# Four modulation rows moved beside the first round and made in 32-column strips, and a weight split moved ahead of the gate

## The chip, the cores and the metric

The kernel runs on one core of a Trainium2 chip. The metric is the device time of that core in microseconds (us), the median of several executions.

## What is computed

One layer of a decoder trunk for 2048 tokens of 1024 channels, all in float32.

```python
c_act = silu(c)
mod = (c_act @ w_mod + b_mod)[:, None, :]          # w_mod is 1024 x 6144
sh1, sc1, g1, sh2, sc2, g2 = split(mod, 6)
u = x * (1.0 + sc1) + sh1
mix = token_mixers(u, w_in, w_out, ...)            # u @ w_in: 2688 columns, four head groups
x = layer_norm(ALPHA * x + (1.0 + g1) * mix)
u = x * (1.0 + sc2) + sh2
ffn = moe_ffn(u, w_router, w13, w2, ws13, ws2)     # 64 experts, 8 of them for each token, and one shared
x = layer_norm(ALPHA * x + (1.0 + g2) * ffn)
```

Only `sh1` and `sc1` are needed before the first projection; `g1`, `sh2` and `sc2` are first read at the end of a round's output projection, and `g2` in the expert stage.

## The kernel before

The program has four parts with a barrier of all engines between them; the order of every engine's instructions is written out by hand, and semaphores tie the engines together.

**Setup** (lines 219 to 384). SyncE loads `w_mod` in 12 pieces of 2 MB (1024 rows by 512 columns) into two buffers, `wm`, each once PE is through with the piece before the last. PE multiplies each piece `j` by `crep`, the activated conditioning vector repeated in 128 columns, so that the result stands in all 128 partitions (8 matmuls, line 343, key `("mod", j)`). DVE adds the bias rows `brow` (line 377), and 1 where a factor is wanted (line 380). Two pieces make a row of 1024: rows 0 and 1 (`sh1`, `1 + sc1`), then `g1p1`, `sh2r`, `sc2p1`, `g2p1`. After piece 6 PE turns rows 0 and 1 into columns (line 351). ACT loads six bias rows at the start, then, after piece 3, the router, LoRA, gate and norm parameters, and after piece 10 `w_out` (4 MB). SyncE then loads `ut`, the first 512 tokens (2 MB), and `wb[0]`, the first block of `w_in` (1.5 MB), which lie where the two `wm` buffers were.

**Mix** (lines 387 to 1308), four rounds of 512 tokens. A round projects the tokens on 21 tiles of 128 columns; tile `n` takes 8 matmuls (line 508, `("proj", n)`) into bank `n % 4`, and three tiles share a block `g` of `w_in`, which SyncE loads one block ahead into `wb[g % 2]` (line 434). ACT takes most tiles out of PSUM (`evac`). DVE mixes, among others: 22, then 34, then 6 taps of a 31-tap convolution (lines 1065, 1067); between the first two groups a chain of reciprocals and products that ends in `"rkk"` (lines 1076 to 1089). PE waits for `"rkk"` after tile 15 (line 532) and makes `("bonus", ct)` (line 535). Behind tile 20 comes the chunked state recurrence, then the output projection with `wout`.

**Expert stage** (lines 1400 to 1843). Blocks of 128 rows: 16 of the shared expert, then those of the 64 experts. For block `b` PE runs `up` (24 matmuls of 512 columns, line 1485; it waits for `w13_low`), turns the rows of block `b + 2` (line 1464), runs `down` of block `b - 1` (12 matmuls, line 1503; it waits for `w2_low`) and turns the hidden block (`turn_h`, line 1472; it waits for `hm_ready`). Float32 products are made of high and low parts: ACT makes the high part of each weight (lines 1556, 1562), DVE the low part (lines 1675, 1685). An expert's `w13` is split in two halves: the first (`SPLIT_A`) during the first block of the expert before it, the second (`SPLIT_B`) during that expert's second block, or during the first if it has one alone. Here is the order on ACT; DVE has the same with `times_up` in the place of `gate`:

```python
next_turn(b, j, SPLIT_A, w13_loaded, h_ready, split13, HALVES[0])
gate(b, q)                       # waits for up(b), then Silu
next_turn(b, j, SPLIT_B, w13_loaded, h_ready, split13, HALVES[1])
copy_x(b + 2, q)
next_turn(b - 1, j - 1, SPLIT_B, w2_loaded, y_ready, split2)
```

DVE also scales the result of `down` into one of two buffers `yo` (line 1731), which it may only overwrite when POOL's scatter-add (line 1805) of two blocks earlier has landed (`yo_free`).

**Final** (lines 1848 to 1943): the last norm and the stores.

Of the kernel before, what the change touches and what calls it, by code (L numbers as in the profile page):

```python
# [91 lines left out]
def build(nc, t):  # L92
# [20 lines left out]

    def stage(tag):
        return [Count(h, tag) for h in handles]
# [106 lines left out]
    wm = [cut(DC, 512) for _ in range(2)]  # L222
    crep = cut(DC, P)
    taken[0] = 0
# [3 lines left out]
    brow = [flat(x) for x in (*tmp[0:5], yd)]  # L228
    listpat = kr[0:NE + 1, :, :, :, :].rearrange("p a b c d -> p (a b c d)").bitcast(I32)
    with nc.Block() as block:  # L230
        @block.gpsimd
        def _(pool):
            do = stepper(pool, PO)
            for a, v in ((ones, 1.0), (ident, 0.0), (maskf, 1.0), (levm, 0.0), (blk1, 0.0), (scan_keep, 1.0), (wri, 0.0),
                         (hid, 0.0), (xb, 0.0), (pd, 0.0), (pc, 0.0), (hlast, 0.0), (state, 0.0), (cum_sel, 0.0), (eye2, 0.0)):
                do(pool.memset(a[tuple([slice(None)] * len(a.shape))], v), ("set", a.name), wait=False)
            for j, v in enumerate((LN_EPS, 1e-12, GN_EPS, 1.0)):
# [24 lines left out]
            do(pool.iota(tok_id[:, :], pattern=[[P, SEQ // P]], base=0, channel_multiplier=1))  # L262

            lp = listpat.rearrange("p (b n c) -> p b n c", n=P, c=2)
            do(pool.memset(lp[:, :, :, 1], 0))
            do(pool.iota(lp[:, :, :, 0], pattern=[[0, CAP // P // 2], [1, P]], base=SEQ, channel_multiplier=0), "list")

        @block.sync
        def _(sp):  # L270
            sp.dma_start(small[:, 0:DC], t["c"].rearrange("a (p c) -> p (a c)", c=DC)).then_inc(XL.sem, 16)
            w = t["w_mod"].rearrange("(p c) n -> p c n", c=DC)
            for j in range(MC):
                if j >= 2:
                    need(sp, PE, ("mod", j - 2))
                c = (WE, WO)[j % 2]
                sp.dma_start(wm[j % 2], w[:, :, j * 512:(j + 1) * 512]).then_inc(c.sem, c.mark(j, 16))
                if j == MC // 2:
                    need(sp, PO, "list")
                    lv = LISTS.rearrange("(e h n) c -> e h (n c)", h=2, n=CAP // 2)  # L280
                    for h in range(2):
                        sp.dma_start(lv[:, h, :], listpat).then_inc(ST.sem, 16)
                    z = flat(hid)[:, 0:D]
                    sp.dma_start(U2[SEQ:SEQ + P, :], z).then_inc(ST.sem, 16)
                    sp.dma_start(YACC[SEQ:SEQ + P, :], z).then_inc(ST.sem, 16)

            need(sp, PE, ("mod", MC - 2))
            sp.dma_start(ut, t["xt"][:, :, 0:TB]).then_inc(SL.sem, 16)
            need(sp, PE, ("mod", MC - 1))
            sp.dma_start(wb[0], t["w_in"][:, 0]).then_inc(SL.sem, 16)  # L290
            sp.wait_ge(ST.sem, 64)
# [4 lines left out]
        def _(act):  # L296
# [8 lines left out]
            for r in range(6):  # L305
                act.dma_start(brow[r], t["b_mod"][0, r * D:(r + 1) * D].partition_broadcast(P)).then_inc(R0.sem, 16)
# [6 lines left out]
            do(act.activation(small[:, 16:18], small[:, 16:18], ACT.Exp, scale=-1.0), "ylam")  # L313
            def load(dst, src):
                act.dma_start(dst, src).then_inc(PL.sem, 16)
                PL.mark("all", 16)
            need(act, PE, ("mod", 3))
            load(wrt[:, :, :], t["w_router"].rearrange("(p c) n -> p c n", c=DC))
            load(lora[:, :], t["lora"])
            need(act, PO, ("set", "wri"))  # L320
            for g, nme in enumerate(("w_rg", "w_ig")):
                for h in range(4):
                    o = 64 * (h % 2)
                    load(wri[o:o + 64, g, h // 2, o:o + 64], t[nme][h])
            load(ln1g[:, :], t["ln1_g"][0, :].partition_broadcast(P))
# [3 lines left out]
            need(act, PE, ("mod", MC - 2))  # L329
            act.dma_start(wout[:, :, :], t["w_out"].rearrange("(t p) n -> p t n", p=P)).then_inc(wout_loaded, 16)  # L330
            act.wait_ge(PL.sem, PL.n)
# [3 lines left out]
        def _(pe):  # L335
            need(pe, AC, ("crep", DC - 1))
            for j in range(MC):
                c = (WE, WO)[j % 2]
                need(pe, c, j)
                if j >= 4:  # L340
                    need(pe, DV, ("mod", j - 4))
# [3 lines left out]
                if j == 6:  # L345

                    need(pe, DV, ("row", 1))
                    for r in range(2):
                        v = rows[r][0:1, :].rearrange("p (n c) -> p n c", c=DC)
                        for k in range(DC):  # L350
                            mm = pe.matmul(bank[5][:, r * DC + k:r * DC + k + 1], v[:, :, k], ones[0:1, 0:1], start=True, stop=True)
                    mm.then_inc(PE.sem, PE.mark("cols"))

        @block.vector
        def _(dve):
# [17 lines left out]
            dve.wait_ge(R0.sem, 6 * 16)  # L373
            for j in range(MC):
# [3 lines left out]
                if j % 2:  # L378
                    if r in (1, 2, 4, 5):
                        do(dve.tensor_scalar(rows[r], rows[r], 1.0, None, ALU.add), ("row", r))  # L380
# [27 lines left out]
    mask_u = maskf[:, :].bitcast(U32)  # L408
    EVEN = lambda n: WE if n % 2 == 0 else WO
# [15 lines left out]
    with nc.Block() as block:  # L425
        @block.sync
        def _(sp):
            for it in range(NTB):
                Count.round = it

                for g in range(1 if it == 0 else 2, NGRP):
                    if g >= 2:
                        need(sp, PE, ("proj", GRP * (g - 1) - 1))
                    sp.dma_start(wb[g % 2], t["w_in"][:, g]).then_inc(EVEN(g).sem, EVEN(g).mark(g, 16))

# [22 lines left out]
        def _(pe):  # L458
            for it in range(NTB):
# [33 lines left out]
                for n in range(NPT):  # L493
# [16 lines left out]
                    mark(mm, ("proj", n))  # L510
                    if it and n == 0:
# [6 lines left out]
                    if n == 8:  # L518

# [11 lines left out]
                    if n == 15:  # L531
                        need(pe, DV, "rkk")
# [9 lines left out]
                need(pe, DV, "bonus")  # L542
# [212 lines left out]
        def _(act):  # L755
            do = stepper(act, AC)
            for it in range(NTB):
# [43 lines left out]

                for n in range(7):
                    evac(n)
                    if it and n == 0:
# [23 lines left out]
                evac(11)  # L828
                evac(12)

                need(act, DV, "csx")
                v = lambda a: flat(a).rearrange("p (a b) -> p a b", b=P)
# [18 lines left out]
                evac(17)  # L851
                evac(18)

# [85 lines left out]
        def _(dve):  # L939
            do = stepper(dve, DV)  # L940
            for it in range(NTB):
# [71 lines left out]

                if it == 0:
                    modulate(0)
                else:
# [18 lines left out]
                def gate_a(n):  # L1035
                    need(dve, PE, ("proj", n))
                    need(dve, AC, ("evac", n - 1))
                    do(dve.tensor_tensor(hid[:, (n - 8) // 2, HALO_A:], bank[n % 4][:, :], ya[:, (n - 8) // 2, :], ALU.mult), ("evac", n), wait=False)
                gate_a(8)
# [30 lines left out]

                need(dve, DV, ("evac", 10))
# [21 lines left out]
                for ct in range(2):  # L1093
                    need(dve, PE, ("bonus", ct))
                    do(dve.tensor_tensor(tmp[1][:, ct, :], bank[6 + ct][:, :], pc[:, 4 + ct, 1:1 + TB], ALU.mult), "bonus", wait=False)
# [10 lines left out]
                for ct in range(2):  # L1106
# [3 lines left out]
                    do(dve.tensor_tensor(x, bank[(19 + ct) % 4][:, :], x, ALU.mult), ("evac", 19 + ct))  # L1110
                need(dve, AC, ("evac", 16))
# [288 lines left out]
    with nc.Block() as block:  # L1400
# [150 lines left out]
        def _(act):  # L1551
# [66 lines left out]
        def _(dve):  # L1618
# [99 lines left out]
            def step(b, q, j):  # L1718
# [3 lines left out]
                next_turn(b, j, SPLIT_A, split13, HALVES[0])  # L1722
                times_up(b, q)
                next_turn(b, j, SPLIT_B, split13, HALVES[1])
# [256 lines left out]
```

## Time and profile before

| | us |
|---|---|
| median of 3 runs | 3390.63 (3385.35 to 3394.78) |
| the profiled execution | 3381.62 |
| its span, first to last instruction | 3379.8 |
| busy: PE | 3031.4 (90%) |
| busy: DVE | 2085.4 (62%) |
| busy: ACT | 1034.4 (31%) |
| busy: POOL | 977.1 (29%) |
| setup, until the first projection matmul | 139.2 |
| expert stage, 177 blocks | 1547 to 3285 |

The page lists for each engine the time it was busy. Busy time is an average over stages with different limits, so the stages that the change touches are read apart: the timeline of an engine (start, length, what it did, and in brackets how long it stood idle before and what ended that), the waits (who waited for whom), and windows (busy time, granted TensorE clock as a share of 2.4 GHz, DMA share and GB/s of a stretch).

### The profile page before, as it was taken

To read this page: it belongs to the slowest core of one execution; us is meant where nothing else is said; L and a number is where in the kernel's file an instruction comes from.
4 is the path that set the end of the run, shared out by engine and by line. 5 is a ranking of instruction groups with operands and counts; after the bars stand their busy time and mean duration, and the time that the engine had idled before them with its cause. 6 is when DMAs were issued, how large, how long until landed. Compare 5 with 4: busy or idle time off the path is not lost. (4 is left out here: it accounts for less than half of the span.)

```text
span 3379.8 us, 60445 instructions
## 1 busy us (share of the span) xinstructions
PE 3031.4 (90%) x17404; PEld 2184.5 (65%) x17405; DVE 2085.4 (62%) x3378; ACT 1034.4 (31%) x1710; POOL 977.1 (29%) x1346
## 2 busy tenths in 40 slices
PE   7798999899989998937999999999999999999980
PEld 3345754565466546626888878887777788878770
DVE  1158577857776786664456566666666566565647
ACT  0022222222222222212233343344444344343421
POOL 2001103111211211032343433334444434434443
PEclk9898999999989998968999999999999999999995
DMA  8510212022102210115678788788888788787865
GB/s 305 205 72 4 88 70 75 1 89 79 65 1 89 88 56 2 39 38 181 176 196 238 192 247 232 215 240 247 246 251 256 223 251 232 205 256 219 249 137 211
DMA packets 111487, 529.54 MB, mean 157 GB/s; under 512 B 15316, under 2 KB 15444, under 8 KB 90762
## 3 DMA queue, kind: packets, MB, share of 16 engines
q1 hardware_dynamic: 52076, 330.34, 27.2%
q0 software_dynamic: 55888, 188.58, 24.1%
q10 hardware_dynamic: 3408, 9.00, 0.8%
q8 instruction: 82, 1.34, 0.2%
q14 instruction: 33, 0.27, 0.0%
HBM read 408.19 MB, written 119.69 MB: 156 GB/s over the span
## 5 line engine op out<-in xcount | busy, mean ns | idle before, releaser
L1485 PE MATMUL bank<-w_high,xt_high 128*128 (+1 forms) x1416 | 569.0, 402 | 43.0 <-DVE w_low L1675 41.8
L508 PE MATMUL bank<-arena 128*128 128x512 f32 x1344 | 587.4, 596 | 15.8 <-DVE arena L947 15.8
L1485 PE MATMUL bank<-w_high,xt_low 128*128 (+1 forms) x1416 | 557.1, 393 | 0.0
L1485 PE MATMUL bank<-w_low,xt_high 128*128 (+1 forms) x1416 | 555.3, 392 | 0.0
L508 PEld LDWEIGHTS bank<-arena 128*128 128x128 f32 x1344 | 254.2, 191 | 329.5 <-issue 309.0
L1675 DVE TENSOR_TENSOR w_low<-raw,w_high (+1 forms) x260 | 306.4, 1220 | 113.8 <-ACT w_high L1556 113.3
L1485 PEld LDWEIGHTS bank<-w_high,xt_high 128*128 128x128 f32 x1416 | 268.7, 190 | 100.1 <-issue 49.0
L1805 POOL DMA_INDIRECT y_acc<-yo,sidx x176 | 300.1, 1705 | 81.4 <-POOL sidx L1803 79.6
L1556 ACT ACTIVATE w_high<-raw (+1 forms) x260 | 261.1, 1053 | 167.5 <-issue 93.5
L1731 DVE SCALAR_TENSOR_TENSOR yo<-bank,list_w,g2p 128x512 f32<-128x512 f32 x320 | 224.9, 744 | 138.7 <-POOLq L1820 69.8
L1503 PE MATMUL bank<-w_high,ht_high 128*128 (+1 forms) x704 | 291.1, 414 | 20.6 <-DVE w_low L1685 20.6
L1485 PEld LDWEIGHTS bank<-w_high,xt_low 128*128 128x128 f32 x1416 | 266.5, 188 | 56.6
L1485 PEld LDWEIGHTS bank<-w_low,xt_high 128*128 128x128 f32 x1416 | 267.4, 189 | 51.8
L1588 ACT ACTIVATE hm<-bank 128x256 f32<-128x256 f32 x177 | 67.8, 383 | 728.8 <-PE bank L1485 728.8
L1709 DVE TENSOR_TENSOR hm<-hm,bank 128x256 f32<-128x256 f32 x177 | 74.2, 419 | 346.3 <-ACT hm L1588 346.2
L1503 PE MATMUL bank<-w_high,ht_low 128*128 (+1 forms) x704 | 278.9, 396 | 0.0
L1503 PE MATMUL bank<-w_low,ht_high 128*128 (+1 forms) x704 | 276.5, 393 | 0.0
L1693 DVE TENSOR_TENSOR xt_low<-bank,xt_high 128x512 fp32r<-128x512 f32 x358 | 230.3, 685 | 71.2 <-ACT xt_high L1569 71.2
L1777 POOL COPY sidx<-list_tok 128x1 int32 x160 | 51.2, 320 | 653.8 <-DMA y_acc<-yo,sidx 649.3
L1569 ACT ACTIVATE xt_high<-bank 128x512 fp32r<-128x512 f32 x358 | 193.3, 591 | 64.0 <-PE bank L1464 63.0
L1464 PEld LDWEIGHTS bank<-ident,xg 128*128 128x128 f32 x1432 | 188.9, 192 | 26.2 <-issue 6.6
L1783 POOL DMA_INDIRECT xg<-u_rows,gidx x167 | 183.0, 1096 | 76.6 <-POOL gidx L1781 73.1
(410 smaller groups left out, 4589.8 us busy)
## 6 DMA issues: line engine op xcount, KB each, us to landing
raw<-in_w SPq DMA_DIRECT2D x65, 2048.0 KB, 10.0
raw<-in_w SPq DMA_DIRECT2D x65, 1024.0 KB, 5.5
arena<-in_w_in SPq DMA_DIRECT2D x28, 1536.0 KB, 6.5
arena<-in_w_mod SPq DMA_DIRECT2D x12, 2048.0 KB, 9.7
arena<-in_xt SPq DMA_DIRECT2D x4, 2048.0 KB, 12.1
factors<-in_x SPq DMA_DIRECT2D x16, 512.0 KB, 13.3
u_rows<-tmp SPq DMA_DIRECT2D x16, 512.0 KB
y_acc<-tmp SPq DMA_DIRECT2D x16, 512.0 KB, 2.6
```

The lines of the kernel that those rows point to most:

```text
L508: mm = pe.matmul(bank[n % 4][:, :], wb[g % 2][:, c, (n % GRP) * P:(n % GRP + 1) * P], ut[:, c, :], start=(c == 0), stop=(c == DC - 1))
L1464: mm = pe.transpose(bank[k // 4][:, (k % 4) * P:(k % 4 + 1) * P], v[:, :, k], ident[:, :])
L1485: mm = pe.matmul(bank[2 + q][:, :], xt_p[q][xp][:, k, :], w13p[wp][:, bass.ds(par * DC + k, 1), :].rearrange("p a n -> p (a n)"), start=(k ...
L1503: mm = pe.matmul(bank[5 + h][:, :], ht_p[q][xp][:, k * P:(k + 1) * P], w2p[wp][:, bass.ds(par * 2 + k, 1), h * 512:(h + 1) * 512].rearrang ...
L1556: act.activation(w13p[0][:, bass.ds(par * DC + k * w, w), :].rearrange("p a n -> p (a n)"), raw13[:, bass.ds(par, 1), k * w * 512:(k + 1) ...
L1569: act.activation(xt_p[q][0][:, 4 * h:4 * h + 4, :].rearrange("p a b -> p (a b)"), bank[h][:, :], ACT.Copy).then_inc(xt_high, 1)
L1675: low = dve.tensor_tensor(w13p[1][:, at, :].rearrange("p a n -> p (a n)"), raw13[:, bass.ds(par, 1), k * w * 512:(k + 1) * w * 512].rearra ...
L1693: dve.tensor_tensor(xt_p[q][1][:, 4 * h:4 * h + 4, :].rearrange("p a b -> p (a b)"), bank[h][:, :], xt_p[q][0][:, 4 * h:4 * h + 4, :].rear ...
L1709: dve.tensor_tensor(hm[q][:, :], hm[q][:, :], bank[2 + q][:, DE:2 * DE], ALU.mult).then_inc(hm_ready, 1)
L1731: dve.scalar_tensor_tensor(out=yo[1 - q][:, c], in0=bank[5 + half][:, :], scalar=scale, in1=g2p1[:, c], op0=ALU.mult, op1=ALU.mult).then_i ...
L1783: pool.indirect_dma_start(out=xg[q][:, :], out_offset=None, in_=U2[:, :], in_offset=bass.IndirectOffsetOnAxis(ap=gidx[q][:, 0:1], axis=0)) ...
L1805: pool.indirect_dma_start(out=YACC[:, :], out_offset=bass.IndirectOffsetOnAxis(ap=sidx[q][:, 0:1], axis=0), in_=yo[q][:, :], in_offset=Non ...
```

## The change

In the setup only pieces 0 to 3 of `w_mod` are multiplied (`EARLY = 4`), with two bias rows. Rows 0 and 1 are turned into columns right behind them. `ut` is loaded after piece 2, `wb[0]` after piece 3. Pieces 4 and 5 are then loaded into the two halves of the `wout` buffer, and the fills of the expert lists come behind them on SyncE's queue. ACT issues its 17 parameter loads after piece 1 (among them the four other bias rows, straight into `g1p1` to `g2p1`), and nothing of these is waited for before the barrier.

In the first round PE makes pieces 4 to 11 between projection tiles. A piece is 8 matmuls of 128 rows by 32 columns, four at a time in the four 32-column strips of the array, two into each (strip `q` sums over chunks `2q` and `2q + 1`). ACT copies the bank of four partial sums out, and one more matmul of 512 columns with `sel4` (ones in rows 0, 32, 64, 96) adds the strips and repeats the sum in all partitions. DVE adds that to the bias row. The two tables say after which tile each piece's strips and its sum come. SyncE loads pieces 6 to 9 behind block 2 of `w_in` and 10, 11 behind block 4, and `w_out` last.

```diff
-            for r in range(6):
+            for r in range(2):
                 act.dma_start(brow[r], t["b_mod"][0, r * D:(r + 1) * D].partition_broadcast(P)).then_inc(R0.sem, 16)
...
-            need(act, PE, ("mod", 3))
-            load(wrt[:, :, :], t["w_router"].rearrange("(p c) n -> p c n", c=DC))
+            need(act, PE, ("mod", 1))
             load(lora[:, :], t["lora"])
...
+    MOD_AFTER = {4: 2, 5: 3, 6: 4, 7: 5, 8: 10, 9: 11, 10: 17, 11: 18}
+    SUM_AFTER = {4: 3, 5: 4, 6: 5, 7: 6, 8: 12, 9: 12, 10: 19, 11: 19}
...
                     sp.dma_start(wb[g % 2], t["w_in"][:, g]).then_inc(EVEN(g).sem, EVEN(g).mark(g, 16))
+                    if it == 0 and g in (2, 4):
+                        for j in range(6, 10) if g == 2 else (10, 11):
+                            need(sp, PE, ("modp", j - 2))
+                            sp.dma_start(wm_late[j % 2], w_mod[:, :, j * 512:(j + 1) * 512]).then_inc(mod_loaded[j % 2], 16)
+                if it == 0:
+                    need(sp, PE, ("modp", MC - 1))
+                    sp.dma_start(wout[:, :, :], t["w_out"].rearrange("(t p) n -> p t n", p=P)).then_inc(wout_loaded, 16)
...
+                    for j in range(EARLY, MC):
+                        if it == 0 and n == SUM_AFTER[j]:
+                            need(pe, AC, ("quarters", j))
+                            mark(pe.matmul(bank[6 + j % 2][:, :], sel4, quarters(j), start=True, stop=True), ("mod", j))
+                        if it == 0 and n == MOD_AFTER[j]:
+                            pe.wait_ge(mod_loaded[j % 2], 16 * (j // 2 - 1))
+                            if j >= EARLY + 2:
+                                need(pe, DV, ("mod", j - 2))
...
+                            for i in range(2):
+                                for q in range(4):
+                                    mm = pe.matmul(bank[6 + j % 2][32 * q:32 * q + 32, :], crep[:, 2 * q + i, 0:32], wm_late[j % 2][:, 2 * q + i, :],
+                                                   start=(i == 0), stop=(i == 1))
+                            mark(mm, ("modp", j))
...
+                def rows_mod(js):
+                    for j in js:
+                        r, o = j // 2, (j % 2) * 512
+                        need(dve, PE, ("mod", j))
+                        row = rows[r][:, o:o + 512]
+                        do(dve.scalar_tensor_tensor(out=row, in0=bank[6 + j % 2][:, :], scalar=0.0 if r == 3 else 1.0, in1=row,
+                                                    op0=ALU.add, op1=ALU.add), ("mod", j), wait=False)
```

DVE runs `rows_mod` for pieces 4 to 7 behind the modulation of `ut`, for 8 and 9 between the scan and the first taps, and for 10 and 11 behind tile 20. In the expert stage one pair of lines changes places on ACT and its counterpart on DVE, for every block:

```diff
                 next_turn(b, j, SPLIT_A, w13_loaded, h_ready, split13, HALVES[0])
+                next_turn(b, j, SPLIT_B, w13_loaded, h_ready, split13, HALVES[1])
                 gate(b, q)
-                next_turn(b, j, SPLIT_B, w13_loaded, h_ready, split13, HALVES[1])
                 copy_x(b + 2, q)
```

**PE, first round, projection tiles 2 to 8.** A row of 8 matmuls into bank 0 to 3 is a tile. Before, tiles 2 to 8 stand alone (line 508):

```order
L508 MATMUL bank2<-arena 128x512 x8
L508 MATMUL bank3<-arena 128x512 x8
L508 MATMUL bank0<-arena 128x512 x8
L508 MATMUL bank1<-arena 128x512 x8
L508 MATMUL bank2<-arena 128x512 x8
L508 MATMUL bank3<-arena 128x512 x8
L508 MATMUL bank0<-arena 128x512 x8
```

In the change, the first of them (line numbers of the changed kernel: 532 a tile, 549 the strips of a piece, 538 its sum):

```order
L532 MATMUL bank2<-arena 128x512 x8
L549 MATMUL bank6<-wout,arena 32x512 x8
L532 MATMUL bank3<-arena 128x512 x8
L538 MATMUL bank6<-yd,arena 128x512
L549 MATMUL bank7<-wout,arena 32x512 x8
L532 MATMUL bank0<-arena 128x512 x8
L538 MATMUL bank7<-yd,arena 128x512
L549 MATMUL bank6<-wout,arena 32x512 x8
L532 MATMUL bank1<-arena 128x512 x8
```

Behind tile 2 stand the strips of piece 4, behind tile 3 its sum and the strips of piece 5, and so on.

**DVE, first round, from the scan's last two products to the reciprocals.** Before:

```order
L1049 TENSOR_TENSOR tmp3<-tmp2 128x1024
L1050 TENSOR_TENSOR tmp0<-tmp3,tmp0 128x1024
L1065 TENSOR_SCALAR ya<-hid,cv 128x512 x2
L1067 SCALAR_TENSOR_TENSOR ya<-hid,cv,ya 128x512 x20
L1076 RECIPROCAL tmp6<-tmp6 128x512 x2
L1077 TENSOR_TENSOR tmp4<-tmp4,tmp6 128x1024
```

In the change (1127 and 1128 are the products of 1049 and 1050, 1143 and 1145 the taps, 1085 `rows_mod`):

```order
L1127 TENSOR_TENSOR tmp3<-tmp2 128x1024
L1128 TENSOR_TENSOR tmp0<-tmp3,tmp0 128x1024
L1085 SCALAR_TENSOR_TENSOR sc2p1<-bank6,sc2p1 128x512
L1085 SCALAR_TENSOR_TENSOR sc2p1<-bank7,sc2p1 128x512
L1143 TENSOR_SCALAR ya<-hid,cv 128x512 x2
L1145 SCALAR_TENSOR_TENSOR ya<-hid,cv,ya 128x512 x20
L1156 RECIPROCAL tmp6<-tmp6 128x512 x2
```

The two additions for pieces 8 and 9, which need the sums behind tile 12, stand ahead of all 22 taps.

## Rows read from the trace of the kernel before

**Rows 1.** The page's head: span.

```profile
span 3379.8 us, 60445 instructions
```

**Rows 2.** Waits of PE, expert stage, 1546 to 3290 us: total us, times, longest.

```profile
PE bank L1485 <- DVE w_low L1675: 41.8, 29, 2.5
PE bank L1503 <- DVE w_low L1685: 20.6, 15, 1.8
```

**Rows 3.** Timeline of PE, setup: start us, us, instructions, count, idle before them.

```profile
24.42 7.13 PE L343 MATMUL bank<-arena 128*128 128x512 f32 x16 [1.09 <-DMA arena<-in_w_mod]
...
40.34 7.13 PE L343 MATMUL bank<-arena 128*128 128x512 f32 x16 [1.10 <-DMA arena<-in_w_mod]
...
74.80 7.76 PE L351 MATMUL bank<-ones,factors 1*128 1x1 f32 x32
...
139.23 61.26 PE L508 MATMUL bank<-arena 128*128 128x512 f32 x136 [15.79 <-DVE arena L947]
```

**Rows 4.** DMA issues, 114 to 124 us: form, count, KB each, median us to landing.

```profile
arena<-in_w_in SPq DMA_DIRECT2D x1, 1536.0 KB, 14.3
```

**Rows 5.** Windows; the last three columns: granted clock, DMA share, GB/s.

```profile
114.50:137.70 23.20, 7.15 (x17) 2.96 (x16) 2.41 (x5) 0.00 (x0) 0.00 (x0) 0.78 0.92 347
...
138.60:144.50 5.90, 5.27 (x6) 2.19 (x7) 3.74 (x8) 0.00 (x0) 0.00 (x0) 0.50 0.74 267
...
144.50:149.00 4.50, 4.50 (x12) 2.11 (x11) 0.00 (x0) 0.00 (x0) 0.00 (x0) 1.00 0.01 3
```

**Rows 6.** Timeline of PE, first round, products in parts of the array.

```profile
302.73 0.69 PE L574 MATMUL bank<-factors 64*64 64x64 f32 x32 [0.36 <-ACT arena L865]
...
346.00 1.96 PE L656 MATMUL bank<-arena 128*64 128x128 f32 x16
...
350.30 0.66 PE L687 MATMUL bank<-arena 128*64 128x128 f32 x8
```

**Rows 7.** Timeline of DVE and PE, first round, tile 12 to the recurrence.

```profile
225.49 1.00 DVE L1065 TENSOR_SCALAR ya<-hid,cv 128x512 f32<-128x512 f32 x2
...
233.33 1.88 PE L530 MATMUL bank<-tmp,blk 128*128 128x512 f32 x4
...
240.78 6.74 DVE L1076 RECIPROCAL tmp<-tmp 128x512 f32<-128x512 f32 x2 [1.03 <-ACT tmp L842]
...
256.84 0.75 DVE L1089 SCALAR_TENSOR_TENSOR tmp<-pc,cv 128x512 f32<-128x512 f32 x1
...
257.64 1.98 PE L535 MATMUL bank<-tmp,blk 128*128 128x512 f32 x4 [1.83 <-DVE tmp L1089]
...
258.88 1.48 DVE L1095 TENSOR_TENSOR tmp<-bank,pc 128x512 f32<-128x512 f32 x2
...
312.68 1.04 PE L592 MATMUL bank<-factors 64*128 64x128 f32 x3 [6.61 <-DVE arena L1168]
```

**Rows 8.** Timeline of ACT, DVE and PE, second block of a two-block expert.

```profile
2167.78 0.38 ACT L1588 ACTIVATE hm<-bank 128x256 f32<-128x256 f32 x1 [5.11 <-PE bank L1485]
...
2169.03 2.01 ACT L1556 ACTIVATE w_high<-raw  x2 [0.87 <-issue]
...
2168.20 0.42 DVE L1709 TENSOR_TENSOR hm<-hm,bank 128x256 f32<-128x256 f32 x1 [3.78 <-ACT hm L1588]
...
2170.44 2.36 DVE L1675 TENSOR_TENSOR w_low<-raw,w_high  x2 [1.82 <-ACT w_high L1556]
...
2171.24 0.39 PE L1472 MATMUL bank<-ident,hm 128*128 128x128 f32 x2
...
2173.12 0.49 PE L1485 MATMUL bank<-w_high,xt_high 128*128 x1 [1.49 <-DVE w_low L1675]
```

**Rows 9.** Windows of two two-block experts.

```profile
2008.40:2028.90 20.50, 18.99 (x93) 15.84 (x93) 13.59 (x19) 9.36 (x15) 7.27 (x12) 1.00 0.86 252
...
2399.20:2420.00 20.80, 19.06 (x96) 15.92 (x94) 13.62 (x18) 9.63 (x15) 10.04 (x12) 1.00 0.79 242
```

**Rows 10.** Timeline of DVE in the second of them.

```profile
2403.28 1.41 DVE L1731 SCALAR_TENSOR_TENSOR yo<-bank,list_w,g2p 128x512 f32<-128x512 f32 x2 [4.86 <-POOLq L1820]
```

More of the change, by code:

```diff
@@ L222, in build @@
     wm = [cut(DC, 512) for _ in range(2)]
+    taken[0] = DC * TB + 2 * DC * GRP * P
     crep = cut(DC, P)
+    sel4 = cut(P)
     taken[0] = 0
@@ L227, in build @@
     rows = [flat(kh), flat(bh), g1p1[:, :], sh2r[:, :], sc2p1[:, :], g2p1[:, :]]
-    brow = [flat(x) for x in (*tmp[0:5], yd)]
+    brow = [flat(tmp[0]), flat(tmp[1]), *rows[2:]]
+    EARLY = 4
+    LATE = 17
+    wm_late = [flat(wout)[:, h * DC * 512:(h + 1) * DC * 512].rearrange("p (c n) -> p c n", c=DC) for h in range(2)]
+    w_mod = t["w_mod"].rearrange("(p c) n -> p c n", c=DC)
     listpat = kr[0:NE + 1, :, :, :, :].rearrange("p a b c d -> p (a b c d)").bitcast(I32)
@@ L271, in _ @@
             sp.dma_start(small[:, 0:DC], t["c"].rearrange("a (p c) -> p (a c)", c=DC)).then_inc(XL.sem, 16)
-            w = t["w_mod"].rearrange("(p c) n -> p c n", c=DC)
-            for j in range(MC):
+            for j in range(EARLY):
                 if j >= 2:
@@ L324, in _ @@
                     load(wri[o:o + 64, g, h // 2, o:o + 64], t[nme][h])
+            load(wrt[:, :, :], t["w_router"].rearrange("(p c) n -> p c n", c=DC))
+            for r in range(2, 6):
+                load(brow[r], t["b_mod"][0, r * D:(r + 1) * D].partition_broadcast(P))
             load(ln1g[:, :], t["ln1_g"][0, :].partition_broadcast(P))
@@ L336, in _ @@
             need(pe, AC, ("crep", DC - 1))
[L337 removed]
+            for j in range(EARLY):
                 c = (WE, WO)[j % 2]
                 need(pe, c, j)
[L340 to L341 removed]
                 for k in range(DC):
@@ L344, in _ @@
                 mm.then_inc(PE.sem, PE.mark(("mod", j)))
[L345 to L352, printed above, removed]
+            for r in range(2):
+                need(pe, DV, ("row", r))
+                v = rows[r][0:1, :].rearrange("p (n c) -> p n c", c=DC)
+                for k in range(DC):
+                    mm = pe.matmul(bank[5][:, r * DC + k:r * DC + k + 1], v[:, :, k], ones[0:1, 0:1], start=True, stop=True)
+            mm.then_inc(PE.sem, PE.mark("cols"))
         @block.vector
@@ L372, in _ @@
             do(dve.tensor_scalar(chalf[:, :], acc, 4.0, None, ALU.mult))
-            dve.wait_ge(R0.sem, 6 * 16)
-            for j in range(MC):
+            dve.wait_ge(R0.sem, 2 * 16)
+            for j in range(EARLY):
                 r, o = j // 2, (j % 2) * 512
@@ L377, in _ @@
                 do(dve.tensor_tensor(rows[r][:, o:o + 512], bank[j % 4][:, :], brow[r][:, o:o + 512], ALU.add), ("mod", j))
-                if j % 2:
-                    if r in (1, 2, 4, 5):
-                        do(dve.tensor_scalar(rows[r], rows[r], 1.0, None, ALU.add), ("row", r))
+                if j == 1:
+                    dve.sem_inc(DV.sem, DV.mark(("row", 0)))
+                if j == 3:
+                    do(dve.tensor_scalar(rows[r], rows[r], 1.0, None, ALU.add), ("row", r))
             need(dve, PE, "cols")
@@ L518, in _ @@
                     if n == 8:
+                        if it == 0:
+                            pe.wait_ge(late_loaded, 16 * LATE)
+                            for j in range(EARLY + 2, EARLY + 4):
+                                need(pe, DV, ("mod", j))
                         need(pe, AC, "lt")
@@ L541, in _ @@
                 need(pe, DV, ("u", 1))
-                need(pe, DV, "bonus")
+                need(pe, DV, ("bonus", 1))
+                if it == 0:
+                    for j in (10, 11):
+                        need(pe, DV, ("mod", j))
                 need(pe, AC, ("g", 1))
@@ L800, in evac, with copy_quarters @@
                         do(act.activation(pd[:, n - 17, HALO_D:], src, ACT.Copy), ("evac", n), wait=False)
+                def copy_quarters(j):
+                    need(act, PE, ("modp", j))
+                    do(act.activation(quarters(j), bank[6 + j % 2][:, :], ACT.Copy), ("quarters", j), wait=False)
                 for n in range(7):
                     evac(n)
+                    if it == 0 and 2 <= n <= 5:
+                        copy_quarters(n + 2)
                     if it and n == 0:
@@ L1069, in tap @@
                         tapped.append(DV.n)
+                if it == 0:
+                    rows_mod(range(EARLY + 4, EARLY + 6))
                 need(dve, DV, ("evac", 10))
@@ L1094, in _ @@
                     need(dve, PE, ("bonus", ct))
-                    do(dve.tensor_tensor(tmp[1][:, ct, :], bank[6 + ct][:, :], pc[:, 4 + ct, 1:1 + TB], ALU.mult), "bonus", wait=False)
+                    do(dve.tensor_tensor(tmp[1][:, ct, :], bank[6 + ct][:, :], pc[:, 4 + ct, 1:1 + TB], ALU.mult), ("bonus", ct), wait=False)
                 for ct in range(2):
@@ L1110, in _ @@
                     do(dve.tensor_tensor(x, bank[(19 + ct) % 4][:, :], x, ALU.mult), ("evac", 19 + ct))
+                if it == 0:
+                    rows_mod(range(EARLY + 6, MC))
                 need(dve, AC, ("evac", 16))
```

63 lines of the change are left out of this document (45 added, 18 removed).

## Prediction

> **What bounds the kernel now.** I read four views in this order. The page's head gives the span, 3379.8 us [rows 1]; the profiled execution took 3381.6, which is 9.0 below the median of the three runs, 3390.6. The sums below are made against 3381.6 and the 9.0 added at the end. A difference under 0.3% (10 us) is what a measurement of this kernel can hardly tell from none.
>
> The timeline of PE in the setup shows twelve products of 7.1 us, each a load of 2 MB behind the other, and then 15.8 us of idle time [rows 3]: the first projection starts at 139.2. Until then PE works for some 93 us (12 x 7.1 and 7.8), on rows of which only the first two are needed at that point. What ends the setup is the landing of `wb[0]`: it takes 14.3 us [rows 4], because 2 MB of `ut`, 4 MB of `w_out` and its own 1.5 MB land together at 347 GB/s [rows 5]. The window of that row is cut at the landing, 137.7; the first projection starts 1.5 later.
>
> In the first round PE is bound except in two places: it waits 1.83 us for `rkk` behind tile 15, and 6.61 us for DVE at the recurrence [rows 7]. So whatever is added on PE ahead of tile 20, and on DVE behind it, is paid in full.
>
> In the expert stage PE is bound, with two kinds of holes: `up` waits 29 times for the low half of `w13`, 41.8 us, and `down` 15 times for that of `w2`, 20.6 us [rows 2].
>
> **The setup.** What goes: eight products and their loads, and `w_out` in front of the barrier. The fourth product ends as before, at 47.5 (40.34 + 7.13) [rows 3]. Behind it come the 16 small matmuls that turn rows 0 and 1, 7.8 us [rows 3], and DVE's copies, so that side allows the first projection at about 57.5. The loads take longer. From the end of the second product, 31.6 (24.42 + 7.13) [rows 3], there are to land: piece 3 (2048 KB), `ut` (2048), `wb[0]` (1536), and ACT's 17 loads, which now stand beside them (3616). That is 9.47 MB, at 347 GB/s 27.3 us, so `wb[0]` lands at 58.9 and tile 0 starts at 60.4. The setup is **78.8 shorter**. Its ends: 81.7 if PE's side decides, and 70 if the small loads pull the rate down to the 267 GB/s of another window [rows 5] (35.5 us, start at 68.6). I take 78.8, since 347 was measured with the same large loads in flight.
>
> **The first round, on PE.** A matmul of 512 columns costs 0.86: two take 1.88 with the tail of 0.16 [rows 7]. The strips of a piece are two matmuls in each of four strips. What the trace shows of sharing the array: eight matmuls of 128 columns in one half of the columns take 1.96, that is one after the other, while four that alternate between the halves take 0.66, two at a time; sixteen of 64 columns in the four quadrants take 0.69, where one after the other would take 1.7, so more than three at a time [rows 6]. Four strips with all 128 rows stand nowhere. Its ends are four at a time, 1.72, with 0.2 to start and drain 1.9; and one at a time, 7.0. Two at a time gives 3.6. I take 1.9, for the quadrants show that four streams can run at once: 8 x 1.9 = **15.2 longer**.
>
> The Trainium skill ("TensorE: Matmul & The Clock Gate", Measured speedup vs the span model) gives 2.38 for three column strips. An estimate from it: four strips at the same share of the ideal take 2.2 us a piece, and the sum would be 2 us larger. No row here shows three or four strips with 128 rows at once.
>
> The sums behind tiles 3, 4, 5, 6 and 19 stand between tiles: 6 x 0.86 = **5.2 longer**. The two behind tile 12 lie inside the next item.
>
> **The new wait on DVE.** `rows_mod` of pieces 8 and 9 stands ahead of the first 22 taps. Before, the taps start at 225.49 and end at 239.75 (1.03 before 240.78); the chain of reciprocals follows until `rkk` at 257.6 (256.84 + 0.75), 16.8 after its start [rows 7]. Tile 12 ends at 233.3, where PE goes on to `ss` [rows 7]. Leaving out the strips, which shift all alike and are counted, DVE is now released there, 1.7 for both sums and 0.75 for the second addition later (1.48 for two reads of a bank [rows 7]): at 235.8, 10.3 late. Queued behind it are 14.3 of taps and 16.8 of chain, so `rkk` comes at 266.9 instead of 257.6. PE, which would be ready at 257.5 with the sums, stands idle 9.4, and with it `bonus`, the gate product and tiles 16 to 20: **9.3 longer**. After 15.8 us of idle time PE runs at 0.50 of its clock, 1.2 GHz, for 5.3 us of work, and so loses 2.6 [rows 5]. A hole of 9.4 I price at **2.5**, with ends 0 and 5.
>
> The additions for pieces 10 and 11 are behind tile 20, where PE waits for DVE: **1.5 longer** [rows 7]. Those for 4 to 7 end 1.5 late but DVE then waits for tile 8: nothing; without that cover 3. ACT's eight copies and POOL's five fills lie in idle time (ACT's copies stand behind its `evac`s, a tile apart). At zero I also put the queue of SyncE. Block 1 of `w_in` now stands behind pieces 4 and 5, the list fills and two stores, 7.9 MB in all, 22.7 us behind `wb[0]`: 81.6, and is needed at 85.6 (60.4 + 3 x 6.9 + 2.6 + 1.9). If the rate is lower, up to 5. Blocks 3 and 5 wait behind pieces 9 and 11 on that queue but have three tiles each. `w_out` is needed only after the recurrence.
>
> First round: 15.2 + 5.2 + 9.3 + 2.5 + 1.5 = 33.7. Setup and round together: **-45**.
>
> **The expert stage.** In the second block of a two-block expert ACT is idle for 5.11 until `up` is done, makes the gate, and only then the high parts; DVE's low parts start at 2170.44 and end at 2172.8; the block's last work on PE is at 2171.24, and `up` of the next expert starts at 2173.12, 1.7 late [rows 8]. Nothing of this split needs that `up`. Moved ahead of the gate, its 2.01 on ACT lie in the 5.11, and its 2.36 on DVE in the 3.78 that DVE is idle [rows 8]. `hm` would still end at 2168.6 (2168.20 + 0.42), with 2.6 until PE needs it. What is late next is PE itself. 29 x 1.7 = 49 would go. Along PE's timeline, 18 of the 29 stand alone and 11 in strings of short experts. There two blocks take 20.5 with the DMA at 0.86 [rows 9]; at 18.8 it would be 0.94. And in the strings where `down` waits, the cause is DVE's wait of 4.86 for POOL's scatter-add to land [rows 10], and the split of `w2` comes behind it; this is untouched, so the 20.6 stays. For the 11 I take 0.8 each: 18 x 1.7 + 11 x 0.8 = **-40**. Ends: 0 and -52.
>
> **Sum.** 3381.6 - 45 - 40 = 3296.6; with the 9.0 to the median 3305.6, say **3306**.
>
> **Rivals.** (a) *The strips share less.* For: no row has four strips of 128 rows, and those of two halves reach exactly two. Against: the quadrants. Two at a time costs 8 x 1.7 = 13.6 more: 3319; one at a time 8 x 5.1 = 41 more: 3347. Chance 0.17. (b) *The freed time of the expert stage turns into waits for the scatter-add and the loads.* For: rows 9 and 10, loads that are issued earlier meet the scatter-adds. Against: in the isolated cases the DMA has room. Half lost is 3326, all lost 3346. Chance 0.18. (c) *The gate becomes late.* The low half now stands ahead of `times_up` for 63 of the 64 experts (the first is split in fixed blocks of the shared one), though only 29 had a wait. Where DVE comes late into the block, `hm`, and with it `turn_h` on PE, is pushed by up to 2.36, against a slack of 2.6 [rows 8]. It decides from 0.7 beyond the slack at every split (63 x 0.7 = 45, what setup and round give); at 1.5 beyond it, nothing would be gained at `up`, and 3391 - 45 + 95 = 3441, slower than before. Against it: in the blocks where DVE is late, PE's `down` is late too. Chance 0.03.
>
> **How the numbers follow.** The forecast has 0.62, and 3306 is its time; with the bounds of the setup and of the cold clock it spans 3293 to 3322. The range reaches over two strips at a time and most of (b): **3288 to 3338**, leaving out (c), the full losses and their sum. Faster by over 0.3% are the forecast, (a), (b), and both together except at the worst of both, 3387: 0.95. Within 0.3%, that worst: 0.02. Slower, (c): 0.03.
>
> **What would show it.** First projection at 60 (57 to 69); strips of a piece 1.9 long, 3.6 or 7 for (a); PE's wait for `rkk` 9.4 instead of 1.83, with half clock behind it; the wait for DVE at the recurrence about as before; `up` waiting for `w_low` a few times instead of 29; `down` waiting as before, or more for (b); a new wait of PE at `turn_h` for (c). The forecast is wrong if the setup ends after 70, if a piece takes over 2.5, or if the expert stage shortens by under 25.

## The result and the profile after

The changed kernel takes 3338.1 us (median of 4 runs), the kernel before beside it 3392.7: the ratio is 0.9852, with an interval from 0.9823 to 0.9881, some 50 us faster. A second measurement of it gave 3338.4 and 0.9847 (0.9825 to 0.9870). Forecast were 3306 with a range from 3288 to 3338: the time lies 0.1 beyond its upper end, and against the 3390.6 of the prediction the gain is 52 us instead of 85. Setup and rounds gave what they should (block 1 of the expert stage starts at 1512.5 instead of 1555.9: -43); the expert stage gave nothing (from there to block 176: 1720.0 instead of 1720.3).

PE in the setup and in the first round (start us, us, instructions, count, idle before them), to hold against [rows 3, 7]:

```profile
40.45 7.13 PE L354 MATMUL bank<-arena 128*128 128x512 f32 x16 [0.98 <-DMA arena<-in_w_mod]
47.51 7.76 PE L360 MATMUL bank<-ones,factors 1*128 1x1 f32 x32
63.91 22.36 PE L532 MATMUL bank<-arena 128*128 128x512 f32 x48 [8.63 <-DVE arena L1013]
86.19 1.92 PE L549 MATMUL bank<-wout,arena 128*32 128x512 f32 x16
...
206.37 3.75 PE L583 MATMUL bank<-tmp,blk 128*128 128x512 f32 x4 [9.54 <-DVE tmp L1169]
210.05 2.09 PE L586 MATMUL bank<-tmp,lora 64*128 64x512 f32 x4
...
254.85 2.04 PE L596 MATMUL bank<-tmp,wri 128*128 128x512 f32 x2 [2.36 <-DVE g2p L1085]
256.69 1.72 PE L597 MATMUL bank<-tmp,wri 128*128 128x512 f32 x2
258.25 1.02 PE L596 MATMUL bank<-tmp,wri 128*128 128x512 f32 x2
```

The fourth product ends at 47.6, as forecast. A piece in four strips (L549) takes 1.92. The wait for `rkk` is 9.54, and `bonus` behind it takes 3.75 where it took 1.98. The windows behind the two waits, with the granted clock in the third column from the right, have it at 0.50, that is 1.2 GHz, and at 0.52; the third window has the full clock back:

```profile
206.37:210.20 3.83, 3.83 (x5) 1.29 (x5) 1.73 (x3) 0.00 (x0) 0.00 (x0) 0.50 0.00 0
254.85:258.25 3.40, 3.40 (x5) 1.47 (x6) 3.26 (x5) 0.69 (x1) 0.36 (x1) 0.52 0.02 5
258.25:260.10 1.85, 1.85 (x5) 0.57 (x3) 1.78 (x3) 1.38 (x2) 0.00 (x0) 1.00 0.00 0
```

Tile 0 is 3.5 us later than forecast, at 63.9. The issues of SyncE say why:

```profile
47.62 0.35 SPq L294 DMA_DIRECT2D arena<-in_w_in  x1
48.01 1.25 SPq L296 DMA_DIRECT2D wout<-in_w_mod  x2
49.31 12.13 SPq L300 DMA_DIRECT2D expert_lists<-factors  x2
61.48 0.37 SPq L302 DMA_DIRECT2D u_rows<-hid  x1
61.89 0.42 SPq L303 DMA_DIRECT2D y_acc<-hid  x1
63.26 0.33 SPq L451 DMA_DIRECT2D arena<-in_w_in  x1
```

`wb[0]` landed at 59.09 (forecast 58.9), but the two fills of the lists took 12.13 us to issue: SyncE came to the barrier, to which every engine waits, only behind L303.

Waits of PE in the expert stage (total us, times, longest), against [rows 2]:

```profile
PE bank L1567 <- DVE xt_low L1775: 19.4, 32, 1.2
PE bank L1585 <- DVE w_low L1767: 18.2, 20, 1.5
PE bank L1554 <- DVE hm L1791: 8.1, 6, 1.6
...
PE bank L1567 <- issue: 3.8, 9, 0.9
```

The 29 waits of `up` for the low half of `w13` (41.8 us) are gone, all of them. In their place `up` waits for `xt_low`, which DVE makes later in the same block, and `turn_h` for `hm`. What DVE waited for shows in the groups of lines of the stage, DVE's `yo` and then what POOL waits for ahead of a scatter-add:

```profile
L1813 DVE SCALAR_TENSOR_TENSOR yo<-bank,list_w,g2p 128x512 f32<-128x512 f32 x320 | 225.5, 747 | 320.0 <-POOLq L1902 255.2 <-PE bank L1585 64.7
...
L1885 POOL TENSOR_TENSOR sidx<-sidx,zero 128x1 int32<-128x1 int32 x176 | 36.2, 206 | 69.7 <-DVE yo L1813 38.8 <-POOL sidx L1859 30.5
L1859 POOL COPY sidx<-list_tok 128x1 int32 x160 | 33.8, 212 | 615.6 <-DMA y_acc<-yo,sidx 612.4 <-issue 3.2
```

The same three of the kernel before:

```profile
L1731 DVE SCALAR_TENSOR_TENSOR yo<-bank,list_w,g2p 128x512 f32<-128x512 f32 x320 | 224.9, 744 | 138.7 <-POOLq L1820 69.8 <-PE bank L1503 68.9
...
L1803 POOL TENSOR_TENSOR sidx<-sidx,zero 128x1 int32<-128x1 int32 x176 | 54.7, 311 | 110.9 <-DVE yo L1731 84.5 <-POOL sidx L1777 25.9
L1777 POOL COPY sidx<-list_tok 128x1 int32 x160 | 51.2, 320 | 653.8 <-DMA y_acc<-yo,sidx 649.3 <-issue 4.5
```

DVE now stands 255 us for `yo_free` (POOL's signal that a scatter-add has landed), where it stood 70. And POOL hardly waits for `yo` any more: 38.8 us in 1720. POOL issues one scatter-add, waits until it has landed, and only then prepares the next, since two may add to one row of `y_acc`. So this is a chain of its own. Over its 176 issues and landings, a landing takes 8.22 us in the mean, and the next issue starts 1.60 later (before 7.81 and 2.01), of which 1.4 is preparation. Before, 84.5 us of it were waits for `yo`, 5% of the stage. That was the most that a faster neighbour could take out of the chain, unless its own steps get shorter.

It is twice the 40 us of the forecast, so this row alone does not say that nothing is gained. The sums over the 176 say what became of the room. Between a landing and the next issue 352 us passed before and 280 now; but from an issue to its landing it was 1374 and is 1446. What the links gave, 72 us, the landings took. Of the last 158 scatter-adds, 35 had no load of weights in flight beside them for more than 0.5 us before (6.3 us in the mean), and now it is 15; 77 had a load of `w13` beside them (9.4 us), and now it is 87 (9.7 us).

Here is one place of it in the changed kernel. First DVE:

```profile
2124.57 1.41 DVE L1813 SCALAR_TENSOR_TENSOR yo<-bank,list_w,g2p 128x512 f32<-128x512 f32 x2 [3.53 <-POOLq L1902]
2125.90 0.41 DVE L1802 TENSOR_TENSOR ht_low<-bank,ht_high 128x256 fp32r<-128x256 f32 x1
2127.73 2.38 DVE L1757 TENSOR_TENSOR w_low<-raw,w_high  x2 [1.41 <-issue]
2130.03 0.41 DVE L1791 TENSOR_TENSOR hm<-hm,bank 128x256 f32<-128x256 f32 x1
2130.36 1.27 DVE L1775 TENSOR_TENSOR xt_low<-bank,xt_high 128x512 fp32r<-128x512 f32 x2
```

and PE:

```profile
2132.17 0.49 PE L1567 MATMUL bank<-w_high,xt_high 128*128 x1 [1.18 <-DVE xt_low L1775]
```

DVE comes out of its wait at 2124.57, and everything that the next `up` needs of it is then behind: low parts, `hm` and `xt_low`. Whether the split stands ahead of the gate's product or behind it, the sum is the same, and `up` is late. The swap pays only where DVE is early and would stand for `up`.

### The profile page after: what moved, and what is told of

Its sections match the earlier page's. It is cut to its first block and busy times, and to the rows that moved or that the text cites. A ratio compares the mean times of both kernels' runs of the same rounds, so it can differ in the third digit from the quotient of the medians.

```text
span 3336.2 us, 60483 instructions
## 1 busy us (share of the span) xinstructions
PE 3007.2 (90%) x17420; PEld 2166.7 (65%) x17421; DVE 2076.8 (62%) x3375; ACT 1052.6 (32%) x1718; POOL 1064.1 (32%) x1351
## 5 line engine op out<-in xcount | busy, mean ns | idle before, releaser
L1865 POOL DMA_INDIRECT xg<-u_rows,gidx x167 | 217.7, 1303 | 64.2 <-POOL gidx L1863 64.2
L1859 POOL COPY sidx<-list_tok 128x1 int32 x160 | 33.8, 212 | 615.6 <-DMA y_acc<-yo,sidx 612.4
L1546 PE MATMUL bank<-ident,xg 128*128 128x128 f32 x1432 | 190.2, 276 | 11.3 <-DVE xt_low L1775 6.3
```

Of the source, the lines that this page charges most:

```text
L1546: mm = pe.transpose(bank[k // 4][:, (k % 4) * P:(k % 4 + 1) * P], v[:, :, k], ident[:, :])
L1865: pool.indirect_dma_start(out=xg[q][:, :], out_offset=None, in_=U2[:, :], in_offset=bass.IndirectOffsetOnAxis(ap=gidx[q][:, 0:1], axis=0)) ...
```

## The experiments

Each run was measured beside the kernel before on the same chip, and each ratio is to that. "New order" is the changed kernel's, the second half of the split ahead of the gate.

**1. The old order in the changed kernel.**

```diff
-                next_turn(b, j, SPLIT_B, w13_loaded, h_ready, split13, HALVES[1])
                 gate(b, q)
+                next_turn(b, j, SPLIT_B, w13_loaded, h_ready, split13, HALVES[1])
...
-                next_turn(b, j, SPLIT_B, split13, HALVES[1])
                 times_up(b, q)
+                next_turn(b, j, SPLIT_B, split13, HALVES[1])
```

> The changed kernel with the gate ahead of the second half of the split again, on ScalarE and VectorE; the work beside the first round stays. By the prediction's own step the swap is worth 40 us, so this would take about 3378. Theory A (the scatter-adds into y_acc, one after the other, set the beat of the expert stage: 176 of them at 8.2 us to land and 1.6 to the next issue) says that the swap moves waits only: 3333 to 3343, the same as the changed kernel, with the 29 waits of up on w_low back. Theory B (the swap gains 40 but issues the loads of w13 earlier, and these slow the scatter-adds) also says 3338, but with the mean landing of a scatter-add back from 8.2 to 7.8 us.

Measured: 3348.7 us, 0.9874 (0.9852 to 0.9896); the changed kernel's 0.9852 and 0.9847 lie at the lower end of that interval. So nearly all the gain is the work taken out of the setup, -43 us (-35 to -50); the swap gives some 10 by the medians and 7 to 9 by the ratios, with intervals that overlap. The 40 of the prediction are excluded. The time is a little above the 3343 of both theories, and this run does not decide between them: `up` waits for `w_low` 32 times again (47.8 us), as theory A says, and the mean landing is 7.89, as theory B says.

**2. The new order alone, in the kernel before** (the diff of 1 the other way round, there).

> The kernel before with the swap alone (second half of the split ahead of the gate and of hm), nothing moved out of the setup. The prediction's step: 3390 - 40 = 3350. What the kernels so far say (3348.7 without the swap and 3338 with it, as long as the scatter-adds follow one another): 3378 to 3384, 10 us at most.

Measured: 3379.9 beside 3383.4, 0.9988 (0.9968 to 1.0009): no difference that can be told, and at most 11 us. The mean landing is 8.19 where it was 7.81, so the longer landings come with the swap and not with the setup. The waits have the changed kernel's form:

```profile
PE bank L1503 <- DVE w_low L1685: 21.5, 22, 1.6
PE bank L1485 <- DVE xt_low L1693: 20.6, 34, 1.2
```

**3. The loads of `w13` started as late as before.** The swap also brings forward SyncE's next load, since it waits for `w13_low`.

```diff
-                        sp.wait_ge(w13_low, i * 2 + q - 1)
+                        sp.wait_ge(w13_free, i * 2 + q - 1)
...
                 times_up(b, q)
+                next_turn(b, j, SPLIT_B, free)
```

(`free` waits for `w13_low` and adds 1 to `w13_free`.)

> The changed kernel, but SyncE starts the next load of w13 only after hm of the block, as late as before the change. Theory B (it is the earlier loads that slow the scatter-adds): the waits of down and turn_h go, landing 7.8 us, 3298 to 3315. Theory A (the chain of scatter-adds is the beat, and the bytes that it shares the DMA engines with are the same wherever the loads begin): no gain, 3333 to 3345.

Measured: 3320.7, 0.9797 (0.9759 to 0.9834), from 3303.6 to 3342.7; mean landing 8.08. It lies between the two theories and its interval meets the changed kernel's. Theory B as I put it (the early loads eat all 40) falls, since the landings stay near the 8.2 of the changed kernel; that the early loads cost nothing isn't shown either. Experiment 9 has a second try. Why the scatter-adds meet loads more often in the new order is left open.

**4. Two tensors for the scatter-adds**, so that one may start before the one ahead has landed. The sum of the two is left out, and with it the odd blocks' part of the output.

```diff
-                pool.indirect_dma_start(out=YACC[:, :], ...
+                pool.indirect_dma_start(out=(YACC, YODD)[q][:, :], ...
...
-                pool.wait_ge(y_added[q], added)
+                pool.wait_ge(y_added[1 - q], added)
```

> The changed kernel with the scatter-adds of odd blocks into a second tensor, so that each may start before the one ahead of it has landed (the sum of the two tensors is left out, so the output lacks the odd blocks' part). Theory A: the chain no longer binds and TensorE's own beat of 9.38 us is left, 176 of it are 1651 against 1720 now: 3270 to 3290, with DVE's wait for yo nearly gone. If the DMA engines' throughput is the bound instead of the chain, two scatter-adds at once take twice as long each, and it stays at 3330 to 3343.

Measured: 3258.9, 0.9628 (0.9610 to 0.9645), 79 us less than the changed kernel and below the 3270 to 3290 of theory A. A scatter-add now takes 8.62 us in the mean, longer, and costs nothing. This row is all that PE waits for in the stage from 1540 us on:

```profile
PE bank L1568 <- DVE xt_low L1776: 2.9, 5, 0.6
```

The DMA engines were not the bound: they moved the same bytes in 4% less time (1646.0 us from block 1 to 176 for 1720.0).

**5. Two tensors and the old order.**

> Two tensors for the scatter-adds (their sum is left out, so the output lacks the odd blocks' part), and the gate ahead of the second half of the split again. Beside the kernel with two tensors and the new order (3258.9). If the prediction's price of the swap (29 waits x 1.7 us and a little: 40 us) is right wherever the chain of scatter-adds does not bind, 3291 to 3306, with the waits of up on w_low back at 42 to 48 us. If the price itself was wrong: 3259 to 3275.

Measured: 3352.1, 0.9894 (0.9874 to 0.9914).

```profile
PE bank L1568 <- DVE w_low L1758: 64.2, 33, 2.4
```

This is above the 3291 to 3306 that the prediction's price gives. With the chain gone the swap is worth 93 us, not 40. The 33 waits are 64.2 of it. They are longer here, up to 2.4, and a lower clock comes behind 16 of them:

```profile
2135.66 0.49 PE L1568 MATMUL bank<-w_high,xt_high 128*128 x1 [2.23 <-DVE w_low L1758]
2135.99 0.39 PE L1568 MATMUL bank<-w_low,xt_high 128*128 x1
```

The 24 matmuls of that `up` take 7.35 instead of 5.74 us, and all of these excesses together 25.6. PE is late by 2.2 at each of them in the mean, where it was 1.6 in the kernel before. Why, I did not find out for all of them. In the block that I looked at, ACT's step into the split is 1.61 long with nothing that the profile shows to wait for, where it was 0.87 [rows 8]. And with the old order the two tensors give nothing (3348.7 and 3352.1): the split behind the gate and the chain are two limits of nearly the same beat.

**6. A shorter link.** Nothing is left out here. The row numbers of the next scatter-add are made while the one ahead is on its way, so that only its issue follows the landing.

```diff
+                next_rows(b + 1, 1 - q, j + 1)
                 pool.wait_ge(y_added[q], added)
                 pool.sem_inc(yo_free, 1)
...
                 pool.wait_ge(yo_right, b + 2)
-                pool.tensor_tensor(sidx[q][:, 0:1], sidx[q][:, 1:2], zero[:, :], ALU.add).then_inc(idx_ready, 1)
+                pool.tensor_tensor(after_yo[:, :], zero[:, :], zero[:, :], ALU.add)
```

> The changed kernel with the row numbers of the next scatter-add made while the one ahead is on its way, so that the step from a landing to the next issue is shorter by some 0.8 us (median 1.42 now). Theory A: each link of the chain that is tight (111 of 176) is shorter by 0.8: up to 89 us, cut off by TensorE's own beat, so 3275 to 3300. If the DMA engines' throughput is the bound: no gain, 3330 to 3343.

Measured: 3291.1, 0.9735 (0.9704 to 0.9766). From a landing to the next issue it is 1.06 in the median instead of 1.42, half of what I had expected, and still the time falls by 47 (38 to 40 by the ratios). The 0.36 at each of 176 links are 63 at most. DVE's wait for `yo_free` is down from 255 to 80.

**7. The shorter link and the old order.**

> Early row numbers for the scatter-add, and the gate ahead of the split again. Beside the kernel with early rows and the new order (3291.1). Two limits with nearly one period (the split behind the gate, and the chain of scatter-adds): lifting the second alone gives nothing, 3340 to 3352, and the swap is then worth 45 to 60. If the shorter chain pays by itself whatever the order: 3295 to 3315.

Measured: 3341.2, 0.9869 (0.9838 to 0.9900), and 51.1 us of waits of `up` for `w_low`. The ratios to the kernel before, of both orders with each of the three chains:

| | old order | new order |
|---|---|---|
| chain as it was | 0.9874 | 0.9852, 0.9847 |
| shorter link | 0.9869 | 0.9735 |
| two tensors | 0.9894 | 0.9628 |

Either step alone gives next to nothing (up to 10 us), both together 47 or 83 us by the ratios.

**8. Half the bytes in each load of `w13`.** The other half of those weights is an older expert's.

```diff
-                        e = load13(i * 2 + q - 1, q)
+                        e = load13(i * 2 + q - 1, q, DC * 256)
```

> The changed kernel with every load of w13 but the first two cut to half its bytes (the other half of the weights is that of an older expert, so the output is another). Theory A with contention (a scatter-add takes 6 to 7 us alone and 10 or more beside a load): fewer of them are long, mean landing 8.2 to about 7.4, and the chain gives back up to 70 us: 3275 to 3300. If the loads do not lengthen the scatter-adds: landing stays at 8.2 and the time at 3330 to 3343.

Measured: 3263.6, 0.9638 (0.9617 to 0.9659), below the 3275 to 3300 expected. The mean landing falls from 8.2 to 7.42 and the stage to 1648.6. DVE's row for `yo` has the chain gone without a change to it:

```profile
L1813 DVE SCALAR_TENSOR_TENSOR yo<-bank,list_w,g2p 128x512 f32<-128x512 f32 x320 | 225.5, 746 | 197.3 <-PE bank L1585 195.2 <-POOLq L1902 2.0
```

So the loads do lengthen the scatter-adds. ACT's own waits for loads (12.7 us between 1550 and 3200 in the changed kernel) are gone here too, so a part of the 75 us may be theirs.

**9. The first round, and all together.** The fills and the two rows of zeros go behind the barrier, and the additions of pieces 8 and 9 behind `rkk`.

```diff
-            for h in range(2):
-                sp.dma_start(lv[:, h, :], listpat).then_inc(first_stored, 16)
...
+                    if it == 0 and g == 1:
+                        for h in range(2):
+                            sp.dma_start(lv[:, h, :], listpat).then_inc(first_stored, 16)
...
-                if it == 0:
-                    rows_mod(range(EARLY + 4, EARLY + 6))
                 need(dve, DV, ("evac", 10))
                 tap(22)
...
+                if it == 0:
+                    rows_mod(range(EARLY + 4, EARLY + 6))
                 need(dve, AC, "em")
```

> The changed kernel with two moves ahead of the expert stage: the fills of the lists and the two rows of zeros are issued by SyncE after the barrier of the setup instead of ahead of it (they held it from 49.3 to 61.5, past the landing of wb at 59.1), and the additions of rows 8 and 9 stand behind rkk on VectorE instead of ahead of the first taps (they wait 13 us for TensorE there, and TensorE then 9.5 for rkk). Expected: tile 0 at 60.4 instead of 63.9 (-3.5), and the wait of 9.5 down to 1 to 2 with the half clock behind it gone (-8 to -10): 3324 to 3330. If the waits only move on, 3336 to 3340.

Measured: 3318.7, 0.9780 (0.9753 to 0.9808), below the 3324 to 3330 expected. These are the rows of SyncE and PE:

```profile
60.34 1.17 SPq L444 DMA_DIRECT2D arena<-in_w_in  x1
61.55 0.98 SPq L448 DMA_DIRECT2D expert_lists<-factors  x2
```

```profile
60.99 9.35 PE L532 MATMUL bank<-arena 128*128 128x512 f32 x15 [6.00 <-DVE arena L1013]
...
196.53 1.96 PE L583 MATMUL bank<-tmp,blk 128*128 128x512 f32 x4 [1.48 <-DVE sc2p L1085]
```

Tile 0 comes 2.9 earlier, the fills take 0.98 to issue, the wait is 1.48 and the clock behind it whole. The second round starts 11.7 earlier (406.4 for 418.1), block 1 of the expert stage 14.2 (1498.3 for 1512.5). The median is 20 less, with runs from 3297.9 to 3322.9; where the other 6 come from is open.

> The changed kernel with early row numbers and with the two moves ahead of the expert stage. If the gains add (3338 - 47 - 20): 3271, within 3262 to 3280, the fastest whose output is whole.

Measured: 3280.1, 0.9689 (0.9660 to 0.9717). The gains add only in part; 9 us are missing, and its range (3272.0 to 3285.4) is wider than that.

> The same, with the loads of w13 started only after hm. If the late start of the loads was worth something by itself (3320.7 against 3338.4): 5 to 15 less than its neighbour without it. If the difference came from the scatter of the runs: the same within 4 us.

Measured: 3273.9, 0.9678 (0.9648 to 0.9707), the fastest of those that compute everything. It is 6 less than its neighbour by the medians, but beside the neighbour's 0.9689 it is no difference that these runs can tell. With experiment 3, the late start of the loads is worth somewhere between nothing and 17 us, which stays open.

## Why the prediction was right or wrong

- **The setup, -78.8: -75.3.** Right were the end of the fourth product, the rate of the loads and the landing of `wb[0]` (59.09 for 58.9). What failed is that I took the barrier to follow the landing. SyncE has to come to it as well, and I had the list fills in the sum as bytes only. It was not the wait for the list itself that SyncE has ahead of them: POOL had written it by 27.8. Experiment 9 gives 2.9 of it back.
- **Strips, 15.2, and sums, 5.2: right.** A piece takes 1.92. Rival (a) falls. The Trainium skill's figure for three strips ("TensorE: Matmul & The Clock Gate", Measured speedup vs the span model) had led to 2.2 as an estimate; this trace, with four strips, is 0.3 below it.
- **The new wait on DVE, 9.3, and the clock, 2.5:** right for the wait, a little high for the clock. The wait is 9.54 where it was 1.83, and with the two sums ahead of it, 1.7, that makes 9.4. `bonus` is 1.8 longer behind it.
- **The last two additions, 1.5: too small.** PE waits 2.36 there and has the two products behind at half clock (2.04 and 1.72 for 1.02 each): 4.1.
- **The wait at the recurrence, "about as before": wrong.** The 6.6 [rows 7] are gone. PE comes there 36 us later after tile 0 than before, and DVE is done. I had counted DVE's additions only as a delay. (The half clock behind that wait went too, 2.7 us, but a lower clock later in the round took as much.) So the first round is 29.4 longer instead of 33.7 (tile 0 to tile 0 of the second: 354.2 for 324.8), and that the sum of setup and round came out at -43 to -46 for -45 is in part luck: errors of 3.5, 2.6 and -6.6 met.
- **The expert stage, -40: nothing.** This is the step that failed, in the words "What is late next is PE itself". The waits did go, as priced. But late next was POOL's chain of scatter-adds. At 66 of its 175 links the next issue came within 1.5 us of the landing before, so these had no room at all; now it is 110. And the 72 us that its other links gave went into longer landings, 0.41 us each in the mean, a term that the sum did not have. It was rival (b) in full, to which I gave 0.18 together with its half. I had seen DVE's wait for it [rows 10] and kept it to the strings of short experts, where `down` waits; I had not added up POOL's own row. And I had reckoned the swap's gain from blocks in which DVE stands for `up`. Where it stands for `yo_free`, low parts, `hm` and `xt_low` are late together in either order.
- **The price of 1.7 a wait** was right for that kernel's waits (1.6 in the mean) and no measure of the swap: with the chain away it gives 93 us, as the old order then has longer waits and a lower clock behind half of them.
- **Rival (c)** came in a trace: six waits of `turn_h`, 8.1 us. They come from the same lateness of DVE. The stage as a whole was no slower for it.

## What to carry to other kernels

Before pricing a wait of the busiest engine, add up for every serial chain beside it (here: issue, landing, preparation, next issue) the row of what it waits for: the time that it waits for the others is the most that a faster neighbour can use. Then count the links without any such wait, and ask whether the chain's own steps grow when more is in flight beside them: here 84.5 us of room were there, and a change priced at 40 gained nothing. Where two chains have nearly the same beat, a change to either looks worthless by itself; the pair of experiments with one of them cut free shows what each is worth. And what can be prepared ahead of a landing shouldn't follow it: with the new order, 0.36 us at each of 176 links were 47 us by the medians.

## What the runs showed of the hardware

- A scatter-add of 128 rows of 4 KB takes 6.2 us when almost only gathers are beside it, and 10.6 beside a load of 2 MB that was issued 2 us earlier (in the changed kernel, issued at 2125.64 and 2102.35). With the load halved the mean of all falls from 8.2 to 7.4.
- An issue on SyncE's queue can be held up: the first of the two fills of 520 KB took 11.8 us to be issued and the second 0.3, with `ut`, `wb[0]` and two pieces (7.7 MB, and some of ACT's small loads) given out before it and not landed. With two pieces and one block of `w_in` out (5.6 MB) both fills took 0.98 together. What in the queue holds the issue isn't shown.
- Four strips of 32 columns with all 128 rows run at once: the 8 matmuls of 512 columns of a piece (16 in the trace's count) take 1.92 us, where one after the other would take 7.0.
The length of the hole alone does not tell: of the 33 waits in experiment 5, the 16 with a lower clock behind them were of 1.82 to 2.35, and the 17 without of 1.53 to 2.23. In the changed kernel three `up`s with two holes just ahead, of 1.3 to 1.7 and of 0.5 to 0.7, took 7.3 at a granted clock of 0.77.
